# Hybrid attention and state-model layer: the tables of the state model move from POOL to DVE, and u is turned a block ahead

## The chip, the cores and the metric

One Trainium2 chip, 8 cores, one launch. Each core computes the outputs of its own 64 of the 512 latent tokens (with one neighbour on each side, 66 rows), and everything that needs all tokens (norms, keys, values, the state model) is computed on every core. The metric is the time of the slowest core in microseconds of the device, the median of several runs.

## The reference

```python
mod = silu(c) @ w_mod + b_mod                     # 6 x 1024, for latent tokens; the same with c_ctx
h   = modulate(rmsnorm(x, norm1_g), sh1, sc1)     # 512 x 1024; hc: 256 context tokens
cq, ckv, kr, u, gl = split(h @ w_in)              # 384, 256, 32, 512, 2048
q   = rope(rmsnorm(rmsnorm(cq) @ w_uq))           # 8 heads x 96
k, v = from rmsnorm(ckv) @ w_ukv, kr              # keys normed per head, rope
a   = softmax(q k^T / sqrt(96)) v  @ w_o_attn     # over 768 tokens
# state model: 32 groups x 64 complex states, 16 channels per group, forward and backward
lam_bar = exp(lam * dt);  b_bar = (lam_bar - 1) / lam * b
x_s = lam_bar * x_{s-1} + b_bar u_s               # both directions, started from the context tokens
y   = u * d_skip + Re(c x)
s   = glu(gelu(y) @ w_glu)
x   = x + g1 * ((sigmoid(ga) * a + sigmoid(gs) * s) @ w_out)
x   = x + g2 * conv_ffn(modulate(rmsnorm(x, norm2_g), sh2, sc2))   # 2816 hidden, width-3 conv
```

All arithmetic is fp32.

## The kernel before

Every engine has its own program, written out by hand in order, and they meet by semaphores. Nothing plans the order at run time: an instruction that waits holds up all that stand behind it on its engine.

**Weights.** They come as panels of up to 1 MB (128 x 2048) in the order of `STREAM`: 8 `mod1`, `ckv`, `kr`, 16 `mod2`, 2 `u`, 2 `cq`, `ukv`, 2 `uq`, 8 `gate`, 2 `wo`, then `glu`, `wout`, `up`, `down`. SP's queue loads them one by one; before each load it waits until the panel that was in the same slot is used. In the early ring of six slots `mod2` panels 2 to 15 go round in four, and `cq` 0 and 1 take the slots of `mod2` 12 and 13, `ukv` that of `mod2` 14, `uq` 0 that of `mod2` 15. The later panels use places in SBUF that the state model gives back (`LATE`, each with a semaphore and a count).

**Start.** TensorE makes the first 8 modulation panels (`mod1`); the other 16 (`mod2`) are made by DVE, one row product of 128 x 1024 with sum per half panel (L1183), with SiLU(c) in `c_row`. TensorE meanwhile does the key/value latents (L1631), the u products (`u_tile`), then `cq`, and then the twelve tiles of `ukv`. Tile t of `ukv` goes to bank t % 4, so tile 4 needs tile 0 read: by ScalarE (squares, key copy) and by DVE (`V`, L1081). DVE gets there after its `mod2` panels, the table `BP_[1]` and the norm of `cq`.

**Tables of the state model.** States come in four blocks (`NB` = 4) of 4 pairs of groups. A block needs: `BP_` (b_bar times powers of lam_bar, 4 tiles of 128 x 512, input side), `CP_` (c times powers, output side, 128 x 576 parts), `E` (powers by chunk, 96 chunks; `EE[0]` for blocks 0 and 1, `EE[1]` for 2 and 3, built by doubling in seven levels of six operations on 16 to 512 elements), a decay, and `bbd`, b_bar as diagonal blocks. POOL builds most of them: BP 0, E 0, BP 2, CP 0, then the norm and rope of q, E 1, CP 2, CP 3, BP 3. DVE builds BP 1 ahead of the cq norm and CP 1 between the `ukv` tiles.

**Attention.** After the norm of the keys (`k_ready`) TensorE turns q and, head by head, the keys (L1702) into banks 0 to 3; ScalarE and DVE copy them out (`kT`), and head h needs head h - 2 copied. Gate panels 5, 6, 7 stand between. Then scores, softmax and values, head by head.

**State model, per block b.** u is reordered into chunks: ScalarE makes `utok`, `utok_b` (`group_order`), TensorE turns them with a permutation (L1810, first direction 0, then 1), ScalarE copies them to `U_` and `Ub` (`chunks_of_u`). TensorE turns BP (L1780, `turn_bp`), which gives `Win_`. Input products U x Win go to banks 2 to 5 (L1829). DVE multiplies by E, adds, scans with the decay (L1419), multiplies back for the own window and writes `SBD` (`state_ready`). `kernels_of_chunks` (TensorE) and `chunk_kernels` (DVE, `Kf`) make the kernel inside a chunk, which goes through DRAM to `TTm`. `outputs` (L1761, L1765) sums states x CP and U x TTm, DVE turns it (`turn_outputs`, L1376). TensorE's order per block is: turn u, turn BP, kernels of block b + 1, input products, outputs of block b - 1. Before the first block come the turned attention output, BP 0 and the kernels of block 0, which DVE must have read (`kf_ready`) before u is turned, since both use banks 0 and 1.

**Rest.** `wo`, `glu`, `wout`, the norm, then 22 `up` panels with the convolution and 11 `down` panels, bound by TensorE.

Of the kernel before, what the change touches and what calls it, by code (L numbers as in the profile page):

```python
# [14 lines left out]
ACT = mybir.ActivationFunctionType  # L15
# [3 lines left out]
P = 128  # L19
# [44 lines left out]
LATE = ((197.375, "v_mm", 2), (113, "y_mm", 2), (181.25, "state_ready", 8), (122, "u_group", 3 * NB), (130, "u_group", 3 * NB),  # L64
        (97, "v_mm", 3), (168, "bp_T", 16), (138, "v_mm", 4), (189.375, "y_mm", 4), (105, "yown_ready", 2))
# [61 lines left out]
T_COLS = slice(384, 512)  # L127
# [87 lines left out]
def build(nc, a, out):  # L215
    ctx = ExitStack()
    with ctx:
# [19 lines left out]
        def small(name, shape, dt=F32):  # L237
# [78 lines left out]
        btmp = at("btmp", 155, [P, PB * 8 * GC])  # L316
# [32 lines left out]
        U_ = [at("U0", 147.125, [P, GB, NK]), at("U1", 8, [P, GB, NK])]  # L349
# [53 lines left out]
        bp_ready, bp1_ready, cp_ready, cp1_ready, e_ready, bbd_zero, bbd_ready = sems(  # L403
            "bp_ready bp1_ready cp_ready cp1_ready e_ready bbd_zero bbd_ready")
# [18 lines left out]

        def pool_tables(b):

            return 2 * max(b - 1, 0)
# [62 lines left out]
        def _(sp):  # L489
# [16 lines left out]
            sp.dma_start(c_row[:, :], a["c"].rearrange("(o n) -> o n", o=1).to_broadcast([P, D])).then_inc(c_in, 16)  # L506
# [4 lines left out]
            for n in range(1, N_LATE):  # L511
                if n == N_OF["u"][0]:
# [41 lines left out]
        def _(pool):  # L554
# [46 lines left out]
            for i in range(6):  # L601
                cmul(z(i + 1), z(i), z(i), tm)

# [20 lines left out]
            for d in range(2):  # L624
# [9 lines left out]
                ch.step(ts(im_, im_, -1.0))  # L634
# [9 lines left out]
            def bp_table(b):  # L644

                pairs = slice(PB * b, PB * b + PB)
                for d in range(2):
# [18 lines left out]
                    pool.wait_ge(bp_ready, pool_tables(b) + d + 1)  # L666

            def cp_table(b):

                pairs = slice(PB * b, PB * b + PB)  # L670
                for d in range(2):
# [14 lines left out]
                    pool.wait_ge(cp_ready, pool_tables(b) + d + 1)  # L686

            def e_table(h):
# [27 lines left out]
                pool.wait_ge(e_ready, h + 1)  # L716
# [12 lines left out]


# [17 lines left out]

            used(pool, last_of(RING_MID, N_LATE))
# [26 lines left out]
        def _(act):  # L776
# [6 lines left out]
            act.wait_ge(c_in, 16)  # L783
            act.activation(c_row[:, :], c_row[:, :], ACT.Silu).then_inc(c_row_ready, 1)
# [35 lines left out]

            act.wait_ge(gain1_ready, 2)
# [78 lines left out]
            def chunks_of_u(b, d):  # L900

                u_ = Ub if d else U_[b % 2]
                if d == 0 and b >= 2:
                    act.wait_ge(y_mm, b - 1)
# [16 lines left out]
            for i in range(H):  # L921
# [4 lines left out]
                if i + 1 < H:  # L926
                    exp(i + 1)
# [1074 lines left out]
```

## Time and profile before

| | |
|---|---|
| median of 3 runs | 458.93 us (458.61 to 459.37) |
| profiled execution | 458.7 us, its slowest core's span 456.9 us |
| spans of the cores | 451.8 to 456.9 us |
| mean granted TensorE clock, that core | 0.933 |
| busy: TensorE / DVE / ScalarE / POOL | 375.1 / 293.6 / 165.2 / 223.0 us |

The profile is of one execution, on the slowest core; its times are microseconds from the first instruction. Engines: PE is TensorE (PEld its weight loads), DVE is VectorE, ACT is ScalarE, POOL is GpSimd, SP is SyncE with the queue of weight loads. L12 is line 12 of the kernel. The granted clock is a share of 2.4 GHz; 0.5 is the lower of the two levels, 1.2 GHz. In a timeline each line has a start, a length and a group of like instructions; a bracket at its end says how long the engine stood idle before, and what released it.

### The profile page before, as it was taken

Reading aid. Unit: us, or ns where it says so; the run is one execution under the profiler, and the core shown is the slowest. Engines: PE = TensorE matmul, PEld = TensorE weight load, DVE = VectorE, ACT = ScalarE, POOL = GpSimd, SP = SyncE. Lnnn points to the kernel's source line nnn. Section 1 sums busy time; section 2 is a strip of 40 time slices with the busy share of each in tenths; the row PEclk is TensorE's granted clock in tenths of the full one; section 3 lists DMA queues with packets and bytes.
Section 4 is the critical chain, followed back from the end, with each engine's and each line's share of the span. In section 5 each row is a group of like instructions: output and inputs, shape, how many; then the busy total and the mean of one; then the engine's idle time right before and its main releaser. Section 6 shows DMA issues by size and latency. Waiting matters only on the chain.

```text
span 456.9 us, 6759 instructions; the slowest of 8 cores (451.8 to 456.9 us)
## 1 busy us (share of the span) xinstructions
PE 375.1 (82%) x2487; PEld 251.1 (55%) x2487; DVE 293.6 (64%) x644; ACT 165.2 (36%) x365; POOL 223.0 (49%) x258
## 2 busy tenths in 40 slices
PE   1058699999990799598986678789987999999995
PEld 0046477544450346375675657665355878888731
DVE  6740284999899999923652996887325466666511
ACT  2565220511120232024565426232133476566410
POOL 1193099999999998999989950111000000000000
PEclk9999789999996699989999587889999899999999
DMA  8999869989993016703802205189999999999200
GB/s 236 337 330 259 302 159 332 343 292 333 289 254 140 0 63 214 276 1 80 244 1 59 58 1 136 40 255 330 340 338 348 341 344 326 331 336 345 85 1 23
DMA packets 22979, 97.34 MB, mean 213 GB/s; under 512 B 3584, under 2 KB 9568, under 8 KB 12962
## 3 DMA queue, kind: packets, MB, share of 16 engines
q1 hardware_dynamic: 22002, 95.20, 65.6%
q10 hardware_dynamic: 944, 1.70, 1.0%
q8 instruction: 20, 0.33, 0.3%
q14 instruction: 13, 0.11, 0.1%
HBM read 94.57 MB, written 2.33 MB: 212 GB/s over the span
## 4 chain that ended last, share of the span: by engine, by line
PE 44%; DVE 9%; issue 2%; ACT 2%; DVEq 0%; ACTq 0%
PE ps L1537 26%; PE ps L1913 4%; PE ps L1713 2%; PE ps L1829 2%; PE ps L1780 2%; PE ps L1894 2%; DVE W L1419 2%; DVE W L1077 2%; PE ps L1702 1%; DVE tmpB L1077 1%; PE ps L1810 1%; PE ps L1761 1%; DVE tmpA L1077 1%; PE ps L1839 1%; PE ps L1722 1%
## 5 line engine op out<-in xcount | busy, mean ns | idle before, releaser
L1183 DVE SCALAR_TENSOR_TENSOR ring<-ring,c_row 128x1024 f32<-128x1024 f32 x32 | 50.0, 1583 | 9.9 <-DMA ring<-in_panels 9.4
L1085 DVE SCALAR_TENSOR_TENSOR cv<-ps,VEC,cv 128x64 f32<-128x64 f32 x88 | 23.0, 282 | 32.5 <-ACT cv L1048 30.9
L1537 PE MATMUL ps<-ring,h2T 128*67 128x256 f32 x176 | 42.2, 383 | 0.3 <-DVE ring_lo L482 0.3
L1537 PE MATMUL ps<-ring,xnT 128*128 128x512 f32 x96 | 41.5, 592 | 0.0
L1537 PE MATMUL ps<-ring,ckv 128*128 128x512 f32 x48 | 24.2, 663 | 14.2 <-DVE V L1081 14.2
L1537 PE MATMUL ps<-ring,hoT 128*66 128x256 f32 (+1 forms) x160 | 33.9, 370 | 0.0
L1579 PE MATMUL ps<-ring,cs 128*32 128x256 f32 x128 | 10.6, 455 | 25.7 <-DMA ring<-in_panels 24.9
L1537 PE MATMUL ps<-up_hi,h2T_hi 128*67 128x256 f32 x88 | 29.0, 330 | 2.9 <-DVE ring_lo L482 2.9
L1537 PEld LDWEIGHTS ps<-ring,xnT 128*128 128x128 f32 x96 | 18.2, 190 | 22.1 <-issue 22.0
L1537 PEld LDWEIGHTS ps<-ring,h2T 128*67 128x67 f32 x176 | 23.3, 141 | 10.9 <-issue 0.5
L638 POOL TENSOR_TENSOR pt<-E,zp 128x512 f32<-128x512 f32 (+5 forms) x28 | 28.7, 1024 | 0.0
L1537 PEld LDWEIGHTS ps<-ring,hoT 128*66 128x66 f32 x160 | 22.3, 140 | 11.1 <-issue 1.1
L763 POOL TENSOR_TENSOR gdiag<-ident,modb 128x1024 f32<-128x1024 f32 x2 | 5.3, 2654 | 45.5 <-PE ps L1810 26.7
L1631 PE MATMUL ps<-kvw,xnT 128*128 128x288 f32 x96 | 26.2, 439 | 1.6 <-DVE xnT L1082 1.6
L482 DVE TENSOR_TENSOR ring_lo<-ring,up_hi 128x1024 fp32r<-128x1024 f32 x22 | 26.6, 1218 | 0.0
L1537 PE MATMUL ps<-up_hi,h2T_lo 128*67 128x256 f32 x88 | 25.2, 286 | 0.0
L1537 PE MATMUL ps<-ring_lo,h2T_hi 128*67 128x256 f32 x88 | 25.0, 285 | 0.0
L1537 PEld LDWEIGHTS ps<-ring,ckv 128*128 128x128 f32 x48 | 9.9, 213 | 27.1 <-DVE V L1081 15.0
L1631 PEld LDWEIGHTS ps<-kvw,xnT 128*128 128x128 f32 x96 | 19.8, 207 | 7.6 <-issue 1.6
L1039 ACT ACTIVATE Usb<-ps,row_scale 67x256 f32<-67x256 f32 x22 | 10.3, 470 | 36.1 <-PE ps L1537 36.1
L476 ACT ACTIVATE up_hi<-ring 128x1024 fp32r<-128x1024 f32 x22 | 23.1, 1048 | 0.0
L638 POOL TENSOR_TENSOR E<-E,zp 128x512 f32<-128x512 f32 (+5 forms) x28 | 20.7, 741 | 2.2
(272 smaller groups left out, 883.8 us busy)
## 6 DMA issues: line engine op xcount, KB each, us to landing
ring<-in_panels SPq DMA_DIRECT2D x78, 1024.0 KB, 15.5
xall<-in_x SPq DMA_DIRECT2D x1, 2048.0 KB, 14.4
TTm<-kf_scratch SPq DMA_DIRECT2D x32, 64.0 KB, 2.6
u_scratch<-ust ACTq DMA_DIRECT2D x6, 256.0 KB, 9.3
ring<-in_panels SPq DMA_DIRECT2D x2, 768.0 KB, 11.1
ustage<-u_scratch SPq DMA_DIRECT2D x8, 192.0 KB, 4.7
ring<-in_panels SPq DMA_DIRECT2D x2, 576.0 KB, 11.2
xall<-in_ctx SPq DMA_DIRECT2D x1, 1024.0 KB, 16.9
```

The source lines that it names most:

```text
L476: act.activation(up_hi[f % 4][:, :], ring[SLOT[n]][:, PW // 2:], ACT.Copy).then_inc(up_hi_ready, 1)
L482: dve.tensor_tensor(ring_lo[SLOT[n]][:, PW // 2:], ring[SLOT[n]][:, PW // 2:], up_hi[f % 4][:, :].bitcast(F32), ALU.subtract).then_inc(up_ ...
L638: ch(pool.tensor_tensor(o_, x_.to_broadcast(shape), y_.to_broadcast(shape), ALU.mult))
L1039: act.activation(Usb[f % 3][:, :], own_bank("up", f)[0:ROWS + 1, 0:256], ACT.Identity, scale=row_scale[:, 0:1]).then_inc(up_read, 1)
L1077: return V_.tensor_tensor(o_, x_, y_, op)
L1085: return V_.scalar_tensor_tensor(out=o_, in0=x_, scalar=s, in1=y_, op0=op0, op1=op1)
L1183: ins = V_.scalar_tensor_tensor(out=w[:, i, :] if last else vjunk[:, :], in0=w[:, i, :], scalar=1.0, in1=c_[:, :], op0=ALU.mult, op1=ALU.m ...
L1419: ch(V_.tensor_tensor_scan(w, decays, w, 0.0, ALU.mult, ALU.add))
L1537: ins = pe.matmul(out_, w_, x_, start=(first and i == 0), stop=(last and i == len(wx) - 1))
L1579: ins = pe.matmul(bank[6 + p % 2][g:g + 32, 0:256], cs[:, k, :], w[:, k, :], start=k < 4, stop=k >= 4)
L1631: ins = pe.matmul(bank[t][:, 0:KVL + ROPE], xnT[:, k, P * t:P * t + P], kvw[:, k, :], start=k == 0, stop=k == KD - 1)
L1913: ins = pe.matmul(bank[4][OWN * half:OWN * half + OWN, :], actT[:, k, :], w[:, kk, 512 * half:512 * half + 512], start=k == 0, stop=k == K ...
```

## The change

- POOL no longer makes BP 0, E 0, BP 2 and CP 0. Until the key norm it only prepares powers (`zp`) and b_bar (`BB`) and does the q norm; E 1 waits for `k_ready`.
- DVE makes E 0, a level behind each of `mod2` panels 0 to 6; BP 0 and BP 1 in halves behind panels 7 to 14; and, behind the key norm and ahead of the copies of qT and kT, BP 2 and CP 0.
- `c_row` is loaded just ahead of the first `mod2` panel, and its SiLU stands behind the `mod1` rows on ScalarE.
- The kernels of chunks go to bank 6 instead of columns of banks 0 and 1; the attention output is turned into bank 7.
- u of a block is turned and copied before the outputs of the block before; there are three `U_`, the third in the place of E 0's first half, so its copy waits for `state_ready` 4.
- `LATE` has the place at 181.25 later and with another condition.

```diff
-            sp.dma_start(c_row[:, :], a["c"].rearrange("(o n) -> o n", o=1).to_broadcast([P, D])).then_inc(c_in, 16)
...
             for n in range(1, N_LATE):
+                if n == N_OF["mod2"][0]:
+                    sp.dma_start(c_row[:, :], a["c"].rearrange("(o n) -> o n", o=1).to_broadcast([P, D])).then_inc(c_in, 16)
...
# POOL
-            bp_table(0)
-            pool.wait_ge(mod1_T, MOD1_PE)
-            e_table(0)
-            pool.wait_ge(kv_done, LAT_TILES + U_TILES)
-            bp_table(2)
-            for i in range(3):
-                pool.wait_ge(u_out[i], 16 * (NT // 3))
-            cp_table(0)
...
+            pool.wait_ge(k_ready, 1)
             used(pool, last_of(RING_MID, N_LATE))
             used(pool, last_of(RING_MID + 1, N_LATE))
             e_table(1)
...
# DVE
+            def e_level(i):
...
+                ch(tt(e[0][:, :, :, new], e[0][:, :, :, old], zr, ALU.mult))
+                ch.step(tt(t1, e[1][:, :, :, old], zi, ALU.mult))
+                ch.step(tt(e[0][:, :, :, new], e[0][:, :, :, new], t1, ALU.subtract))
+                ch(tt(e[1][:, :, :, new], e[1][:, :, :, old], zr, ALU.mult))
+                ch.step(tt(t1, e[0][:, :, :, old], zi, ALU.mult))
+                ins = tt(e[1][:, :, :, new], e[1][:, :, :, new], t1, ALU.add)
...
+            def bp_half(b, d, r):
...
+                ch(tt(o_, bi if r else br, lr, ALU.mult))
+                ch.step(tt(t1, br if r else bi, li, ALU.mult))
+                ins = tt(o_, o_, t1, ALU.subtract if r else ALU.add)
...
             for q in range(9):
                 mod2_panel(q)
+                if q < 7:
+                    e_level(q)
+                if q == 7:
+                    V_.wait_ge(eD_ready, 1)
+                    V_.wait_ge(bb_ready, 2)
+                    bp_half(0, 0, 0)
+                if q == 8:
+                    bp_half(0, 0, 1)
...
             for q in range(9, 16):
                 mod2_panel(q)
+                if q < 11:
+                    bp_half(0, 1, q - 9)
+                elif q < 15:
+                    bp_half(1, (q - 11) // 2, (q - 11) % 2)
...
             ch.wait()
             V_.wait_ge(k_ready, 1)
+            for d in range(2):
+                for r in range(2):
+                    bp_half(2, d, r)
+            for i in range(3):
+                V_.wait_ge(u_out[i], 16 * (NT // 3))
+            for i in range(12):
+                cp_part(0, i)
+                ch.wait()
             for j in range(2):
                 V_.wait_ge(q_T, j + 1)
...
                 if b:
                     turn_outputs(b - 1)
-                if b + 1 < NB:
+                if b == 0:
+                    chunk_kernels(0)
+                elif b + 1 < NB:
                     chunk_kernels(b + 1)
...
+                if b == 0:
+                    chunk_kernels(1)
# ScalarE
+                if d == 0 and b == 2:
+                    act.wait_ge(state_ready, 4)
+                if d == 0 and b >= 3:
+                    act.wait_ge(y_mm, b - 2)
...
+            group_order(0, (0,))
+            chunks_of_u(0, 0)
+            windows(0)
+            chunks_of_u(0, 1)
+            act.wait_ge(o_T, 1)
...
# TensorE
+            pe.wait_ge(consts_in, 16 * 7)
+            turn_u(0, 0)
+            turn_bp(0)
+            turn_u(0, 1)
+            pe.wait_ge(o_evac, H)
+            products_of_u(0)
+            turn_attention()
+            kernels_of_chunks(0)
+            for b in range(NB):
+                if b + 1 < NB:
+                    turn_u(b + 1, 0)
+                    turn_u(b + 1, 1)
+                    kernels_of_chunks(b + 1)
                 if b:
                     outputs(b - 1)
+                if b + 1 < NB:
+                    turn_bp(b + 1)
+                    products_of_u(b + 1)
```

## Rows read from the trace of the kernel before

**Rows 1.** Timeline of PE, 124 to 215 us: start, length, group, idle before.
```profile
124.28 5.36 PE L1537 MATMUL ps<-ring,hoT 128*66 128x192 f32 x32
...
150.84 8.31 PE L1537 MATMUL ps<-ring,ckv 128*128 128x512 f32 x12 [14.16 <-DVE V L1081]
...
159.17 8.80 PE L1537 MATMUL ps<-ring,ckv 128*128 128x512 f32 x20
...
171.68 17.43 PE L1537 MATMUL ps<-ring,hoT 128*66 128x256 f32 x80
...
194.49 2.79 PE L1702 MATMUL ps<-ident,ksb 128*96 128x128 f32 x12 [4.92 <-DVE ksb L1077]
...
200.83 1.47 PE L1702 MATMUL ps<-ident,ksb 128*96 128x128 f32 x12
...
212.43 2.77 PE L1713 MATMUL ps<-kT,qT 96*66 96x384 f32 x8 [0.60 <-DVE kT L1336]
```

**Rows 2.** Timeline of DVE, modulation half panels and the key rsqrt.
```profile
74.33 1.30 DVE L1183 SCALAR_TENSOR_TENSOR ring<-ring,c_row 128x1024 f32<-128x1024 f32 x1 [7.42 <-DMA ring<-in_panels]
...
94.45 1.23 DVE L1183 SCALAR_TENSOR_TENSOR ring<-ring,c_row 128x1024 f32<-128x1024 f32 x1
...
99.30 0.18 DVE L1082 TENSOR_SCALAR stk<-stk 128x6 f32<-128x6 f32 x1
99.51 0.17 DVE L1082 TENSOR_SCALAR rl<-stk 128x6 int32<-128x6 int32 x1
```

**Rows 3.** Timeline of DVE, table BP 1, first value copy, end of q statistics.
```profile
124.54 0.68 DVE L1077 TENSOR_TENSOR BP<-BB,LP 128x512 f32<-128x512 f32 x1
125.14 1.53 DVE L1077 TENSOR_TENSOR btmp<-BB,LP 128x512 f32<-128x512 f32 x1
...
142.12 0.94 DVE L1077 TENSOR_TENSOR own_st<-own_st 66x1 f32<-66x1 f32 x1
...
150.31 0.47 DVE L1081 TENSOR_SCALAR V<-ps,rl 128x256 f32<-128x256 f32 x1
...
178.71 0.16 DVE L1085 SCALAR_TENSOR_TENSOR qst<-qst 66x8 f32<-66x8 f32 x1
```

**Rows 4.** Loads into the weight tiles, issue to landing, all 83.
```profile
DMA to landing us min/median/max: 4.8/14.8/31.9
```

**Rows 5.** Timeline of POOL, table E 1, levels of 16, 64, 128, 512 elements.
```profile
186.60 0.23 POOL L638 TENSOR_TENSOR E<-E,zp 128x16 f32<-128x16 f32 x1
...
194.63 0.30 POOL L638 TENSOR_TENSOR E<-E,zp 128x64 f32<-128x64 f32 x1
...
196.68 0.40 POOL L638 TENSOR_TENSOR E<-E,zp 128x128 f32<-128x128 f32 x1
...
203.60 1.05 POOL L638 TENSOR_TENSOR E<-E,zp 128x512 f32<-128x512 f32 x1
```

**Rows 6.** Timeline of DVE, first operation of each state block.
```profile
249.70 0.96 DVE L1077 TENSOR_TENSOR W<-ps,E 128x768 f32<-128x768 f32 x1 [8.51 <-PE ps L1829]
...
269.72 0.96 DVE L1077 TENSOR_TENSOR W<-ps,E 128x768 f32<-128x768 f32 x1
...
287.58 0.96 DVE L1077 TENSOR_TENSOR W<-ps,E 128x768 f32<-128x768 f32 x1 [5.41 <-PE ps L1829]
...
302.45 0.96 DVE L1077 TENSOR_TENSOR W<-ps,E 128x768 f32<-128x768 f32 x1 [1.35 <-PE ps L1829]
```

**Rows 7.** Timeline of PE, state model: BP 0, kernels of block 1, outputs 3.
```profile
235.40 1.91 PE L1780 MATMUL ps<-ident,BP 128*128 128x128 f32 x16
...
244.33 2.46 PE L1537 MATMUL ps<-CP,bbd 128*32 128x128 f32 x32 [0.63 <-ACT Ub L907]
...
313.64 1.06 PE L1761 MATMUL ps<-CP,SBD 128*10 128x128 f32 x32
```

**Rows 8.** Busy time by engine in one stretch, clock, DMA share and GB/s.
```profile
254.20:261.30 7.10, 6.43 (x33) 5.83 (x33) 7.07 (x4) 3.75 (x7) 6.94 (x4) 0.50 0.45 92
```

**Rows 9.** Timeline of ACT, copies of u of block 0.
```profile
241.83 0.87 ACT L907 ACTIVATE U<-ps 128x384 f32<-128x384 f32 x2 [1.23 <-PE ps L1810]
```

More of the change, by code:

```diff
@@ L1216, in _ @@
             V_.wait_ge(c_row_ready, 1)
+            V_.wait_ge(zp_ready, 1)
+            E = EE[0]
+            ch(V_.memset(E[:, :, 0, :, 0:1], 1.0))
+            ch.step(V_.memset(E[:, :, 1, :, 0:1], 0.0))
+            def e_level(i):
+                at_ = 1 << i
+                n = min(at_, NK - at_)
+                e = [E[:, :, r] for r in range(2)]
+                sh = [P, 2, 8, n]
+                zr, zi = (zp[:, i, r, 0:16].rearrange("p (b x) -> p b x", b=2)[:, :, :, None].to_broadcast(sh) for r in range(2))
+                t1 = btmp[:, 0:16 * n].rearrange("p (b x k) -> p b x k", b=2, x=8)
+                new, old = slice(at_, at_ + n), slice(0, n)
+                ch(tt(e[0][:, :, :, new], e[0][:, :, :, old], zr, ALU.mult))
[4 more added lines that the diff above has]
+                ins = tt(e[1][:, :, :, new], e[1][:, :, :, new], t1, ALU.add)
+                if at_ + n == NK:
+                    ins.then_inc(eD_ready, 1)
+                else:
+                    ch.step(ins)
@@ new lines, in bp_half @@
+            def bp_half(b, d, r):
+                pr, sh = slice(PB * b, PB * b + PB), [P, PB, 8, GC]
+                br, bi = (BB[:, s, d, pr, None, :].to_broadcast(sh) for s in range(2))
+                turns = [LP[:, s, 0:9, :].rearrange("p q (d m) -> p d m q", d=2)[:, d, pr, :] for s in range(2)]
+                lr, li = ((v[:, :, 0:8] if d == 0 else v[:, :, ::-1][:, :, 1:9])[:, :, :, None].to_broadcast(sh) for v in turns)
+                o_ = BP_[b][:, r, d].rearrange("p m (q c) -> p m q c", c=GC)
+                t1 = btmp[:, 0:512].rearrange("p (m q c) -> p m q c", m=PB, c=GC)
+                ch(tt(o_, bi if r else br, lr, ALU.mult))
+                ch.step(tt(t1, br if r else bi, li, ALU.mult))
+                ins = tt(o_, o_, t1, ALU.subtract if r else ALU.add)
+                if r:
+                    ins.then_inc(bpD_ready, 1)
+                    V_.wait_ge(bpD_ready, 2 * b + d + 1)
+                else:
+                    ch.step(ins)
@@ L1743, in _, with turn_attention @@
             weigh_values(H - 1)
-            pe.wait_ge(o_evac, H)
-            for k in range(4):
-                ins = pe.transpose(bank[0][:, ROWS * k:ROWS * k + ROWS], otok[:, P * k:P * k + P], ident[0:ROWS, 0:ROWS])
-            ins.then_inc(o_T, 1)
+            def turn_attention():
+                for k in range(4):
+                    ins = pe.transpose(bank[7][:, ROWS * k:ROWS * k + ROWS], otok[:, P * k:P * k + P], ident[0:ROWS, 0:ROWS])
+                ins.then_inc(o_T, 1)
             def outputs(b):
```

167 lines of the change are left out of this document (73 added, 94 removed).

## The prediction

> **What bounds the kernel now.** I read the table of waits first, for the long gaps of TensorE, and then the timeline of each engine around every gap. Three stretches matter.
>
> (1) The key and value products. TensorE finishes the u products, runs cq at 124.28 and the first four tiles of ukv, and then stands 14.16 us until DVE copies the first value tile at 150.31 [rows 1, 3]. DVE is late: behind its modulation panels the input table of block 1 keeps it from 124.54 to 142.12, and the cq norm until 150.31. Both are stretched by POOL, which builds tables at the same time: the first of the twelve table operations is followed after 0.60 us by the next, while all twelve average 17.58 / 12 = 1.47 us [rows 3]. The panels suffer too: four half panels with POOL on 16-element work take 4.85 us (1.21 each) [rows 2].
>
> (2) After the key norm TensorE turns the keys, heads 0 and 1 at 194.49 (4.92 us of waiting before them), then gate panel 5, then head 2 at 200.83. The scores start at 212.43 [rows 1]. DVE has nothing else in its way there, it copies qT and kT as they come.
>
> (3) The state model, from 235.40 to the last output products at 313.64 [rows 7]. DVE does a block in 20.0 us when POOL still works (249.70 to 269.72), and in 302.45 to 313.64 = 11.2 us alone; it waits 8.51, 5.41 and 1.35 us for the input products [rows 6]. Behind this stage TensorE is the bound to the end, with weights loaded well ahead; a shift here is a shift of the end.
>
> **The change in stretch 1.** POOL's last table work is the turning of B; after that it is silent until the q norm. DVE takes over: seven levels of E (six operations each) behind panels 0 to 6, and eight half tables of BP (three operations each, blocks 0 and 1) behind panels 7 to 14. The load of c_row behind the first weights moves no byte that lies ahead of panel 2, and the SiLU on ScalarE falls in its wait for gain1, so panel 2 is still there at 74.3 [rows 2] and what the start wins ends in that wait. Levels 0 and 1 lie in the same wait (7.42 us).
> From 74.3, until panel 14 is done: 13 panels at 2.43 us (31.6), E levels 2 to 6, seven halves, the key rsqrt (2.3, as at 99.30 to 101.6). A small dependent operation costs 0.21 us [rows 2], one of 512 elements 0.60 if it follows freely and about 0.71 if it waits for its forerunner (its duration of 0.68 [rows 3] and the signal). A half is then 0.60 + 0.71 + 0.71 = 2.0 us, and the five levels (64, 128, 256, 512, 512 elements) 1.3 + 1.6 + 2.5 + 4.0 + 4.0 = 13.4. Sum: 74.3 + 31.6 + 13.4 + 14.1 + 2.3 = 135.7.
> This matters beyond DVE, since cq takes the ring slots of panels 12 and 13, and ukv that of panel 14. So the cq weights are loaded only after about 127 and TensorE, ready near 123, now waits for them. The ukv weights land 4.8 us [rows 4] after 135.7, at 140.5. DVE ends panel 15 at 140.2 and the cq norm, some 12 small operations and one of 384 without POOL, at 143.7: early enough, as TensorE has to do four tiles first. Then TensorE bounds: 48 products at 8.64 / 20 = 0.432 us [rows 1] are 20.7, the turns of cq 0.3, uq 3.9 (167.8 to 171.7), and 1.5 for a clock that has not come back (0 to 3.0): uq ends at 166.9 instead of 171.7.
> From there to the finished keys it was 194.5 - 171.7 = 22.8 us. Of this the q statistics ended at 178.87 [rows 3], 7.2 us in; without table work on POOL that is 1.3 + about 2.1 = 3.4. The other 15.6 stay, since POOL's q norm still runs against them. Keys at 166.9 + 18.9 = 185.8, 8.7 earlier (bounds 7 and 10.5).
>
> **Stretch 2, where it is given back.** Behind the key norm and ahead of the qT and kT copies DVE now makes BP of block 2 (4 x 2.0 = 8.1 us) and CP of block 0, twelve operations of 576 elements that each wait, 0.78 us by the 512-element rows: 9.3. That is 17.4 us with no contention, in a place where DVE had nothing in its way. The transposes of head 2 need the copy of head 0, so TensorE turns heads 0 and 1, does gate panel 5, and stands. POOL starts E of blocks 2 and 3 at the same moment. Its ops go one against one with DVE's 24, and its first 24 are the small levels, 16 to 128 elements, 0.23 to 0.40 us [rows 5]. At 512 against 512 DVE lost 1.47 - 0.67 = 0.80 us to a POOL operation of 1.05 [rows 3, 5], so a POOL operation costs DVE its length less 0.25: almost nothing up to 64 elements, 0.15 at 128. I take 1.5 us (bounds 0 and 4.9, the latter if POOL gets further). DVE is free at 185.8 + 18.9 = 204.7, head 2 starts 1.3 later at 206.0.
> Then the clock. After its 14.16 us gap TensorE did 12 products in 8.15 us that cost 5.18 at full clock, 3.0 lost [rows 1]; the gap here is 15 us, so 3.0 again (1.5 to 3). The rest is 212.43 - 200.83 = 11.6, as before. Scores at 206.0 + 11.6 + 3.0 = 220.6, 8.2 later than before. For the group order that ScalarE now does inside attention I allow 0.3: attention ends 8.5 later.
>
> **Stretch 3, in times of the kernel before, from the end of attention.** Turning u and BP ahead of everything, with kernels of chunks in a bank of their own, takes out of the way: the attention transpose, the kernels of block 0 and DVE's reading of them. TensorE turns u (0.6, less than half of the 1.91 for sixteen wider turns of BP), BP (1.8) and u again, ScalarE copies 0.87 us twice behind them [rows 7, 9], and the products take 2.8: block 0's input is ready near 241.6 instead of 249.6 [rows 6]. DVE works on it against POOL (same tables of block 3 as before), so the stretched 20.0 us stay, plus 1.6 for the kernels of blocks 0 and 1: state 0 at 263.2 (was 269.7).
> Now a new wait. U of block 2 lies in the E table of block 0, so ScalarE may copy it only after state 0. Behind that copy in TensorE's order are the second turn of u, the kernels of block 2 and outputs 0: 0.6 + 2.46 + two halves of 1.2 = 5.4 us at full clock, up to 8.4 at the lower level. TensorE has stood about 6 us by then, and before it ran the stretch 254.2 to 261.3 at clock 0.50, 1.2 GHz [rows 7, 8]. DVE wants outputs 0 at 266.7 and gets them near 272. State 1 comes at 281, 1.2 us ahead of before. From there the old idle time is gone: blocks 2 and 3 take 12.2 (with the kernels of a block) and 11.2 with about 1 us of waiting, end 305.5 instead of 313.64. The gain is 8.1; it is 11.4 if TensorE stays at full clock, 6.2 if outputs 1 are also late.
>
> **Sum.** -8.7 + 16.9 + 0.3 - 8.1 = +0.4 us. The profiled execution took 458.7 us (span 456.9), 0.2 below the median 458.93; 459.3 is the forecast against that median.
>
> **Rivals.**
> *The state model gains all it can* (27%). TensorE, now denser, keeps 2.4 GHz: 3.3 us more there, and 1.5 less in the restart at head 2. 459.3 - 4.8 = 454.5. For it: its work in this stage comes closer together, and its mean clock was 0.933 over the span. Against it: after the gaps of 14.16 and 4.92 us, and in the stretch shown of this stage, the work ran slow [rows 1, 8]. It decides from about 1.3 us of gain over the forecast, where the kernel turns measurably faster than before.
> *POOL takes more from DVE behind the key norm* (15%). If each POOL operation blocked DVE for its whole length, 24 of them (12 of about 0.25, 6 of 0.30, 6 of 0.40 [rows 5]) would add 7.2 us rather than 1.5, and the time would be 465.0. Against it: at 512 elements 0.25 us of each pair overlapped.
> The Trainium skill states this rule (SBUF — State Buffer, Who interferes with whom): a VectorE instruction with two SBUF inputs and a GpSimd instruction that reads SBUF exclude each other for the whole instruction. By that rule the sum would be 465.0, by the pair measured here 459.3.
> *The panels pace the weights more than I think* (8%). If levels and halves run 5 us longer, or the loads of cq and ukv land in the usual 14.8 us instead of 4.8, the keys are as late as before and the whole change costs: 466.
>
> **Chances.** The forecast's own case has 50%, with 456.5 to 462. A measurement of this kernel can tell about 0.2% (0.9 us) from no change. Of the forecast's case 12 points fall below that, 15 within, 23 above; the first rival gives 25 faster and 2 same; the others 22 slower and 1 same. Faster 0.37, same 0.18, slower 0.45. The range, 454 to 465, leaves out about 2 in 10, at the far ends of both sides; with every bound at its good or bad end at once the sum would be 451 or 467.
>
> **What would show it.** In the profile after: DVE half panels of 1.2 us from 74 on; TensorE idle before cq (about 8 us) and before ukv, released by DMA; the value copy no longer the releaser; keys ready near 186; then DVE in one block of some 19 us and TensorE idle 13 to 15 us before head 2, released by the kT copy; scores near 220. In the state model, DVE waiting about 5 us in block 1 for the transposed outputs, and the last output product about 70 us behind the end of attention (78 before). Wrong would be: keys later than 190, DVE operations there at 1.4 us, or no wait in block 1.

## The result and the profile after

The changed kernel takes 463.75 us (median of 4 executions, 463.17 to 471.77) against 459.15 us (458.61 to 459.79) for the kernel before, run beside it on the same chip. The ratio is 1.0095, with a 95% interval of 1.0075 to 1.0116: slower by 4.4 us, more than the 0.2% that can be told from no change. Forecast were 459.3 us, 454 to 465, with slower as the likeliest of the three signs (0.45). The profiled execution took 463.17 us; its slowest core is 3, with a span of 461.3 (before: core 0, 456.9). Ratios leave disturbed executions out, medians do not, so where the two differ the ratio is to be read.

The page of the changed kernel, its first part and the rows of DVE and POOL in 40 slices of 11.5 us:

```profile
span 461.3 us, 6776 instructions; the slowest of 8 cores (454.5 to 461.3 us)
PE 367.9 (80%) x2487; PEld 244.6 (53%) x2487; DVE 300.2 (65%) x724; ACT 163.9 (36%) x365; POOL 122.4 (27%) x179
...
DVE  6740653999997879992574993998324466666511
...
POOL 1193090000000006599988991100100000000000
```

POOL's row shows the change at once: nothing in slices 7 to 15 (69 to 173 us), where it built tables before. Its row was then:

```profile
POOL 1193099999999998999989950111000000000000
```

Its busy time falls from 223.0 to 122.4 us, DVE's rises only from 293.6 to 300.2. So the work moved to DVE cost DVE little more in sum than the contention had. Where it stands is what counts. The timeline of PE (start, length, group, idle before and its releaser), to be held against [rows 1]:

```profile
133.76 7.28 PE L1585 MATMUL ps<-ring,hoT 128*66 128x192 f32 x32 [15.07 <-DMA ring<-in_panels]
143.39 13.98 PE L1585 MATMUL ps<-ring,ckv 128*128 128x512 f32 x28 [2.35 <-DMA ring<-in_panels]
157.39 8.80 PE L1585 MATMUL ps<-ring,ckv 128*128 128x512 f32 x20
...
169.90 17.43 PE L1585 MATMUL ps<-ring,hoT 128*66 128x256 f32 x80
...
188.60 1.52 PE L1750 MATMUL ps<-ident,ksb 128*96 128x128 f32 x12 [0.82 <-DVE ksb L1074]
...
208.13 2.77 PE L1750 MATMUL ps<-ident,ksb 128*96 128x128 f32 x12 [14.55 <-DVE kT L1378]
...
221.72 2.77 PE L1761 MATMUL ps<-kT,qT 96*66 96x384 f32 x8 [0.60 <-DVE kT L1378]
```

The 14.16 us that TensorE stood behind DVE's first value copy are gone. In their place it waits 15.07 us for DMA ahead of the own latents (cq) and 2.35 us ahead of ukv, since the weights of cq and ukv take the places that the modulation panels give back. So uq ends only 1.8 us earlier (at 169.90, before 171.68). The keys come 5.9 us earlier, at 188.60 instead of 194.49: the other 4.1 us are gained behind uq, most of them because the q statistics, with no table work on POOL beside them, end 3.4 us behind it instead of 7.2. Then head 2 waits 14.55 us for the copies of head 0, where it had no wait, and the scores are 9.3 us late. Behind the attention the timeline of DVE answers to [rows 6], here around the blocks 0 and 1 of the state model:

```profile
251.08 0.96 DVE L1074 TENSOR_TENSOR W<-ps,E 128x768 f32<-128x768 f32 x1 [4.43 <-PE ps L1870]
...
259.97 5.36 DVE L1465 TENSOR_TENSOR_SCAN W<-decay,W 128x768 f32<-128x768 f32 x2
...
270.15 4.81 DVE L1074 TENSOR_TENSOR SBD<-tmpA,tmpB 64x80 f32<-64x80 f32 x4
...
286.08 0.45 DVE L1418 STREAM_TRANSPOSE yturn<-ps 128x256 f32<-128x256 f32 x1 [7.53 <-PE ps L1815]
...
289.14 3.41 DVE L1465 TENSOR_TENSOR_SCAN W<-decay,W 128x768 f32<-128x768 f32 x2
...
293.58 1.04 DVE L1074 TENSOR_TENSOR SBD<-tmpA,tmpB 64x80 f32<-64x80 f32 x4
```

State 0 is at 274.96, state 1 at 294.62, and outputs 3 begin at 318.05. That is 74.1 us behind the end of attention (243.92); before it was 79.0 (233.05 + 1.60 = 234.65, to 313.64 in [rows 7]). Sum on the slowest cores: keys -5.9, keys to scores +15.2, attention 0, state model -4.9, tail 0 (143.3 us behind the last state in both): +4.4.

Why outputs 0 come late in block 1 stands in ScalarE's own order:

```profile
275.00 0.22 ACT L943 ACTIVATE decay<-r 128x8 f32<-128x8 f32 x1 [11.36 <-DVE SBD L1074]
275.11 0.91 ACT L945 ACTIVATE decay<-r 128x380 f32<-128x380 f32 x2
275.93 0.84 ACT L930 ACTIVATE bbd<-BB 64x256 f32<-64x256 f32 x2
276.79 0.87 ACT L896 ACTIVATE U<-ps 128x384 f32<-128x384 f32 x2
278.72 1.13 ACT L896 ACTIVATE Ub<-ps 128x384 f32<-128x384 f32 x2 [1.05 <-PE ps L1856]
```

ScalarE stands 11.36 us for state 0, then makes the decays of block 1 and the diagonal blocks of block 2, and only then the copy of U for which TensorE's queue stands.

### The profile page after: what moved, and what is told of

Same layout as the page of the kernel before. It is cut to its first block, busy times and chain, and to the rows that moved or that the text cites. A ratio compares the mean times of both kernels' runs of the same rounds, so it can differ in the third digit from the quotient of the medians.

```text
span 461.3 us, 6776 instructions; the slowest of 8 cores (454.5 to 461.3 us)
## 1 busy us (share of the span) xinstructions
PE 367.9 (80%) x2487; PEld 244.6 (53%) x2487; DVE 300.2 (65%) x724; ACT 163.9 (36%) x365; POOL 122.4 (27%) x179
## 3 DMA queue, kind: packets, MB, share of 16 engines
HBM read 94.57 MB, written 2.33 MB: 210 GB/s over the span
## 4 chain that ended last, share of the span: by engine, by line
PE 48%; DVE 29%; DMA 7%; issue 6%; SPq 5%; ACT 3%; DVEq 0%; ACTq 0%
PE ps L1585 32%; DVE ring L1180 6%; DMA ring<-in_panels 4%; PE ps L1971 4%; DVE BP L1074 3%; DVE btmp L1074 3%; DMA xall<-in_x 3%; PE ps L1761 2%; DVE E L1074 2%; PE ps L1952 2%; SPq L518 2%; SPq L499 2%; DVE W L1465 2%; PE ps L1811 2%; PE ps L1646 1%
## 5 line engine op out<-in xcount | busy, mean ns | idle before, releaser
L1180 DVE SCALAR_TENSOR_TENSOR ring<-ring,c_row 128x1024 f32<-128x1024 f32 x32 | 39.8, 1245 | 13.7 <-DMA ring<-in_panels 12.7
L1585 PE MATMUL ps<-ring,hoT 128*66 128x256 f32 (+1 forms) x160 | 36.2, 387 | 15.1 <-DMA ring<-in_panels 15.1
L1585 PEld LDWEIGHTS ps<-ring,hoT 128*66 128x66 f32 x160 | 23.3, 148 | 27.6 <-issue 16.8
L1585 PEld LDWEIGHTS ps<-ring,xnT 128*128 128x128 f32 x96 | 18.2, 190 | 22.1 <-issue 22.0
L562 POOL TENSOR_TENSOR qsb<-qsb,qst 66x768 f32<-66x768 f32 x1 | 1.5, 1540 | 104.2 <-DVE qst L1082 104.2
L1679 PE MATMUL ps<-kvw,xnT 128*128 128x288 f32 x96 | 25.2, 427 | 1.6 <-DVE xnT L1079 1.6
L1585 PE MATMUL ps<-ring,ckv 128*128 128x512 f32 x48 | 22.8, 634 | 2.4 <-DMA ring<-in_panels 2.4
L1750 PE MATMUL ps<-ident,ksb 128*96 128x128 f32 x48 | 7.2, 311 | 15.4 <-DVE kT L1378 14.6
L1971 PE MATMUL ps<-ring,actT 128*64 128x512 f32 x88 | 19.3, 595 | 0.0
L1585 PEld LDWEIGHTS ps<-ring,ckv 128*128 128x128 f32 x48 | 9.6, 202 | 14.3 <-issue 11.4
## 6 DMA issues: line engine op xcount, KB each, us to landing
xall<-in_x SPq DMA_DIRECT2D x1, 2048.0 KB, 13.5
```

The lines of the kernel that those rows point to most:

```text
L1180: ins = V_.scalar_tensor_tensor(out=w[:, i, :] if last else vjunk[:, :], in0=w[:, i, :], scalar=1.0, in1=c_[:, :], op0=ALU.mult, op1=ALU.m ...
L1585: ins = pe.matmul(out_, w_, x_, start=(first and i == 0), stop=(last and i == len(wx) - 1))
L1679: ins = pe.matmul(bank[t][:, 0:KVL + ROPE], xnT[:, k, P * t:P * t + P], kvw[:, k, :], start=k == 0, stop=k == KD - 1)
L1971: ins = pe.matmul(bank[4][OWN * half:OWN * half + OWN, :], actT[:, k, :], w[:, kk, 512 * half:512 * half + 512], start=k == 0, stop=k == K ...
```

## The experiments

All twelve start from the changed kernel; each ratio is against the kernel before, on the same chip. The stages are read from the timelines of PE and DVE of each run's slowest core, as above: the start on panel 2 (DVE's first half panel of it, which the landing releases), keys (first transposes of ksb), from there to the scores, the attention, from the end of the last weighted values to the last state (the end of the last SBD group), and the span behind that. Panel 2 lands at another time on every core and in every run, so keys are to be compared by their distance from it. In us:

```
kernel           panel 2   keys   to scores  attention  to state 3  behind it  ratio
before             74.3   194.5     17.9       22.2        78.9      143.3   1
after              76.6   188.6     33.1       22.2        74.1      143.3   1.0095
e_state_only       73.2   194.3     19.4       22.2        74.0      143.2   0.9882
e_no_block         77.3   190.3     16.4       22.2        73.9      143.2   0.9756
e_pool_ukv         78.6   197.2     18.3       22.2        74.4      141.7   0.9937
e_spread           77.0   190.6     21.6       22.2        85.4      143.3   1.0125
e_gaps             76.6   188.4     17.6       22.3        80.5      143.0   0.9895
e_u2_own           78.4   189.6     33.1       22.2        68.0      144.6   0.9969
e_both             78.7   197.2     18.4       22.2        69.1      143.3   0.9769
e_spread_u2        77.3   189.1     21.6       27.1        78.4      143.1   1.0024
e_gaps_u2          76.8   186.9     17.6       22.3        80.0      144.6   0.9869
e_state_u2         77.3   194.7     18.1       22.2        68.0      141.6   0.9707
e_halves_behind    76.8   189.0     33.4       22.2        75.1      144.6   1.0096
e_crow_first       76.6   188.8     33.3       22.2        74.1      143.3   1.0071
```

**The state-model half alone.** Tables made as before, c_row first, the new order of the state model kept.

```diff
+            bp_table(0)
+            pool.wait_ge(mod1_T, MOD1_PE)
+            e_table(0)
...
+            bp_table(2)
...
+            cp_table(0)
...
-                if q < 7:
-                    e_level(q)
```

> Only the state-model part of the change: the tables are made as in the kernel before (BP 0, E 0, BP 2, CP 0 on GpSimd from 70 us on, BP 1 on VectorE in one piece behind the panels) and the row of c is loaded first, but the state model is in the new order, with its own PSUM bank and the turned chunks a block ahead. Theory A (the change's two halves are separate: the tables' new places cost 9.3 us up to the scores, the new order gives 4.9 us behind the attention): keys at 194, head 2 about 6.3 us later, attention as before, end at 458.9 less 4.9: 454 us (452.5 to 455.5). Rival B (the new order's gain comes from GpSimd having E 1, CP 2 and CP 3 done at other times, so that without the tables' part it isn't there): 457.5 to 459.5 us.

Measured: 454.85 us, ratio 0.9882 (0.9860 to 0.9905). Theory A holds: with the tables where they were, the new order gives 4.9 us in the state model (78.9 to 74.0) and 5.4 us by the ratio, and the tables' new places make of this gain a loss of 4.4.

**The block behind the key norm left out.**

```diff
-            for d in range(2):
-                for r in range(2):
-                    bp_half(2, d, r)
...
-                cp_part(0, i)
...
+                    pool.memset(BP_[2][:, r, d], 0.0).then_inc(zero_made, 1)
...
+                    pool.memset(CP_[0][:, r, d], 0.0).then_inc(zero_made, 1)
```

> The changed kernel with the making of BP 2 and CP 0 left out of the computation: both tables are filled with zeros by GpSimd behind the last modulation panel (8 fills), and VectorE has nothing between the key norm and the heads. Theory A (the block's own price is the 14.55 us of head 2's wait less the 0.8 to 1 us that remains of it, and only what meets GpSimd later is given back): attention ends 13 us earlier and the whole is at 451.5 us (449.5 to 454). Rival B (the stages behind give back half or more of it, because GpSimd's CP 3 and BP 3 then stand beside state blocks 0 and 1): 455 to 459 us.

Measured: 449.74 us, ratio 0.9756 (0.9711 to 0.9800). This kernel leaves the two tables out; GpSimd fills them with zeros between 143.6 and 147.8 us. In its stages only one thing moves by more than 2 us: keys to scores 16.4 instead of 33.1 us. The block costs 16.7 us there and 15.6 us by the ratios, and nothing behind it gives anything back: the state model takes 73.9 as against 74.1. Rival B falls.

**The block given to GpSimd beside the key and value products.**

```diff
+            pool.wait_ge(mod2_used, 16)
+            pool.wait_ge(kv_done, LAT_TILES + U_TILES)
+            bp_table(2)
...
+            cp_table(0)
```

> The changed kernel, with BP 2 and CP 0 (24 operations) given back to GpSimd, but behind the last modulation panel (about 138 us): they run beside the key and value products instead of beside the panels, and VectorE has nothing between the key norm and the attention heads. Theory A (the 14.55 us that TensorE waits for head 2's keys are this block and nothing else, and what stands behind moves with them): head 2's keys are turned about 6.3 us behind the first ones, as before the change, so at 195 in place of 208; GpSimd needs about 34 us (CP 3 and BP 3 take 17.1 each) and is done at 172 to 174, just in time for its query norm; the keys may come up to 2 us later because both engines read SBUF there. The whole ends 11 to 13 us earlier: 451 us (449 to 454). Rival B (the wait only uncovers another one, GpSimd's query norm or the state model's start, so the wait of head 2 is not worth its length): 458 to 464 us. Rival C (contention beside the key and value products gives most of it back, the keys over 5 us later): 455 to 458 us.

Measured: 456.76 us, ratio 0.9937 (0.9915 to 0.9960): rival C. The wait of head 2 is gone (keys to scores 18.3), but the keys come 8.6 us later than with the change. Of these 2.0 us are panel 2, which landed at 78.60 on this run's slowest core and at 76.59 on that of the change; from there to the keys it is 118.6 us instead of 112.0, so the contention costs 6.5. The two timelines of DVE show where. First the changed kernel, POOL idle:

```profile
143.10 0.17 DVE L1082 SCALAR_TENSOR_TENSOR gain<-modb,VEC 128x8 f32<-128x8 f32 x1
...
144.49 0.15 DVE L1074 TENSOR_TENSOR own_st<-own_st 66x1 f32<-66x1 f32 x1
144.68 0.34 DVE L1082 SCALAR_TENSOR_TENSOR own_st<-own_st 66x1 f32<-66x1 f32 x2
...
147.53 0.48 DVE L1078 TENSOR_SCALAR V<-ps,rl 128x256 f32<-128x256 f32 x1 [1.67 <-ACT ksb L854]
...
150.24 0.75 DVE L1074 TENSOR_TENSOR dtmp<-CT,LP 128x576 f32<-128x576 f32 x1
```

Then the experiment, with POOL making BP 2:

```profile
145.00 1.09 DVE L1089 SCALAR_TENSOR_TENSOR gain<-modb,VEC 128x8 f32<-128x8 f32 x1
...
148.71 0.95 DVE L1081 TENSOR_TENSOR own_st<-own_st 66x1 f32<-66x1 f32 x1
149.69 1.21 DVE L1089 SCALAR_TENSOR_TENSOR own_st<-own_st 66x1 f32<-66x1 f32 x2
...
153.36 0.47 DVE L1085 TENSOR_SCALAR V<-ps,rl 128x256 f32<-128x256 f32 x1
...
156.16 1.10 DVE L1081 TENSOR_TENSOR dtmp<-CT,LP 128x576 f32<-128x576 f32 x1
```

An operation on one element per partition, 0.15 us alone, takes up to 1.1 us, about the length of a GpSimd operation beside it (1.10 to 1.27). The chain of the cq norm grows from 2.8 us (143.10 to 145.86) to 8.4 (145.00 to 153.36), and the similar chain of the q statistics from 2.7 to 6.4. The value copies, which read PSUM, keep their 0.47. The Trainium skill (SBUF — State Buffer, Who interferes with whom) says that a VectorE instruction which uses the shared port pair and a GpSimd one exclude each other entirely; these small operations agree.

**The block spread over the gaps, GpSimd helping.**

```diff
             for h in range(H):
...
+                for half in {1: (0, 1), 3: (2,), 5: (3,)}.get(h, ()):
+                    bp_half(2, half // 2, half % 2)
...
+            cp_table(0)
             e_table(1)
```

> The changed kernel without its block behind the key norm, and without giving it to GpSimd beside the key and value products, where it met VectorE's small operations. BP 2 is made by VectorE in its idle gaps between the turned heads (two quarters behind head 1, one behind heads 3 and 5; 4.1 and 2.1 us into gaps of 5.4 and 3.7 us), CP 0 by GpSimd behind the key norm, ahead of E 1. Theory A (the block costs its 14.55 us of wait because it stands in one piece ahead of the heads; the small operations of the norms stand behind a GpSimd operation each when the two meet): the keys come at 188 to 189 as with the change, head 2 about 6.3 us behind them, at 195, TensorE waits for no later head over 0.5 us, and the end comes 12 to 13 us earlier: 451 us (449 to 453.5). Rival B (E 1, now 16 us later, holds the decays of block 0, which wait for it, or CP 3 and BP 3 come late for block 3): 455 to 459 us. Rival C (the block is worth no more than where GpSimd did it beside the products): 456 to 458 us.

Measured: 464.97 us, ratio 1.0125 (1.0090 to 1.0161), outside all three. Up to the end of attention it behaves nearly as A said: keys to scores are 11.5 us shorter, though TensorE waits 2.33 us ahead of one later pair of heads and 1.62 us ahead of the scores, where A allowed 0.5. Then the state model takes 11.3 us more than with the change. In its DVE timeline, block 1, against POOL's of the same time:

```profile
277.58 0.45 DVE L1414 STREAM_TRANSPOSE yturn<-ps 128x256 f32<-128x256 f32 x1 [7.70 <-PE ps L1811]
...
278.79 2.04 DVE L1077 TENSOR_TENSOR W<-W,tmpA 128x768 f32<-128x768 f32 x1
280.75 1.86 DVE L1077 TENSOR_TENSOR W<-W,tmpB 128x768 f32<-128x768 f32 x1
282.64 5.22 DVE L1461 TENSOR_TENSOR_SCAN W<-decay,W 128x768 f32<-128x768 f32 x2
```

```profile
280.09 1.70 POOL L637 TENSOR_TENSOR BP<-BB,LP 128x512 f32<-128x512 f32 x1
281.75 1.81 POOL L637 TENSOR_TENSOR pt<-BB,LP 128x512 f32<-128x512 f32 x1
283.65 2.60 POOL L659 TENSOR_TENSOR BP<-BP,pt 128x512 f32<-128x512 f32 x1
```

The two sums of products (W with tmpA and tmpB) take 2.04 and 1.86 us instead of 0.95, the scans 5.22 instead of 3.41. State block 1 lasts 28.1 us (266.3 to 294.4), with the change 19.7. Rival B had GpSimd's lateness right and its form wrong: no engine waits for CP 3 or BP 3, they arrive in time and slow DVE down. The pieces in the gaps suffered as well: most took 1.6 to 1.9 us beside CP 0, where 0.69 is their time alone.

**The same pieces, GpSimd untouched.**

```diff
+                for i in {1: range(7), 3: range(7, 12)}.get(h, ()):
+                    cp_part(0, i)
+                    ch.wait()
+                for i in {5: range(5), 7: range(5, 6)}.get(h, ()):
+                    bp2_step(i // 3, i % 3, dtmp[:, 0:512])
...
+            for i in range(6, 12):
+                bp2_step(i // 3, i % 3, W[:, 0].rearrange("p d m k -> p (d m k)")[:, 0:512])
```

> The changed kernel with the same 24 operations of BP 2 and CP 0 on VectorE, and GpSimd's work untouched, but cut into pieces: CP 0 and a half of BP 2 in VectorE's idle gaps between the turned heads (7, 5, 5 and 1 operations behind heads 1, 3, 5 and 7), the other half behind its two copies of the windows, where it waits 4.43 us for the first products. Theory A (the block costs because it stands in one piece ahead of the heads, and the gain of taking it away was lost in the spread version only because GpSimd's tables, 16 us later, met VectorE in state block 1): head 2 at 195 to 196, attention's end 11 to 13 us earlier, GpSimd done with BP 3 at about 275, so state block 1 costs at most 2 us more than with the change; the end at 452 us (450 to 455). Rival B (the state model 12 us earlier meets GpSimd's CP 3 and BP 3 in both its first blocks, whoever makes BP 2 and CP 0): 456 to 460 us. Rival C (pieces do not fit the gaps and delay the heads): attention's end less than 9 us earlier.

Measured: 454.80 us, ratio 0.9895 (0.9864 to 0.9925), at the upper end of A. Keys to scores fall to 17.6 us, so 18 operations fit the gaps. The last six do not: behind the window copies they meet CP 2 and CP 3 on GpSimd.

```profile
230.91 1.83 DVE L1074 TENSOR_TENSOR BP<-BB,LP 128x512 f32<-128x512 f32 x1
232.77 1.59 DVE L1074 TENSOR_TENSOR W<-BB,LP 128x512 f32<-128x512 f32 x1
234.40 1.59 DVE L1074 TENSOR_TENSOR BP<-BP,W 128x512 f32<-128x512 f32 x1
...
241.08 0.96 DVE L1074 TENSOR_TENSOR W<-ps,E 128x768 f32<-128x768 f32 x1
```

Six operations that take 4.2 us alone took 10.2, where 4.4 us of idle time were to be had, so block 0 began 5.7 us late.

**The chunks of u of block 2 in a place of their own.**

```diff
-        U_ = [at(f"U{i}", kb, [P, GB, NK]) for i, kb in enumerate((147.125, 8, 180.25))]
+        U_ = [at(f"U{i}", kb, [P, GB, NK]) for i, kb in enumerate((147.125, 8, 193.375))]
...
-                    act.wait_ge(state_ready, 4)
+                    act.wait_ge(v_mm, 1)
...
                 chunks_of_u(b + 1, 1)
+                if b == 1:
+                    decays(1)
```

> The changed kernel, with the forward chunks of u of block 2 in a place of their own (193.375 kb), so that ScalarE's copy waits for the first products and no longer for state 0, and with ScalarE's decays of block 1 behind both copies of block 2. Theory A (the 7.53 us that VectorE waits in block 1 for outputs 0 come from TensorE's queue: the copy of u for block 2 begins only when state 0 is there, and the turn of u, the chunk kernels and outputs 0 stand behind it): outputs 0 follow state 0 within about 2 us, VectorE's wait falls from 7.5 to below 2.5, and the end comes 4 to 6 us earlier: 459 us (457.5 to 460.5). Rival B (VectorE's second part of block 1 would wait anyway, for decays 1, which need state 0 too, or for ScalarE): at most 1.5 us: 462 to 464 us.

Measured: 458.35 us, ratio 0.9969 (0.9948 to 0.9990): A. DVE's wait falls from 7.53 to 1.00 us, and the state model takes 68.0 us instead of 74.1. The edit does two things, it gives u its own place and puts the decays of block 1, which wait for state 0 as well, behind both copies; what either gives alone was not run. The line of the wait:

```profile
280.48 0.45 DVE L1421 STREAM_TRANSPOSE yturn<-ps 128x256 f32<-128x256 f32 x1 [1.00 <-PE ps L1818]
```

**Combinations.** First the place of u together with the block on GpSimd.

> The two edits together: BP 2 and CP 0 on GpSimd beside the key and value products, and the chunks of u of block 2 in a place of their own. Theory A: they stand in different stages and add up: 463.7 less 12 less 5 is 447 us (444 to 450). Rival B: with the attention 12 us earlier GpSimd's CP 2, CP 3 and BP 3 or the late weight panels become late and take the second gain: 450 to 453 us.

Measured: 448.87 us, ratio 0.9769 (0.9748 to 0.9790). That is in A's range, but by other terms than A's: it took 12 us for the block, and the run above gave 7. Against the changed kernel the parts alone gave 1.6% and 1.3%, together 3.2%: they add, and the 0.3% left over is within what the four intervals leave open.

> The same with the chunks of u of block 2 in their own place. Theory A (stages add): 451 less the 5.4 us that this place gave alone: 445.5 us (443.5 to 448.5). Rival B (GpSimd's tables for blocks 2 and 3 come late once the state model is faster): 450 us or more, with a wait of TensorE for CP or BP in blocks 2 and 3.

Measured: 460.25 us, ratio 1.0024 (0.9999 to 1.0050): B's size, but no engine waits for a table. The state model takes 78.4 us, with the SBD operations at 5.12 and 5.55 us in blocks 0 and 1 (1.04 alone): again contention. On the slowest core a second cost is added. Its attention lasts 27.1 us instead of 22.2, since TensorE, which had waited 2.32 and 3.00 us for DVE's copies, runs the first scores at a granted clock of 0.50, the lower level. The line gives start and end, the length, the busy time of PE, PEld, DVE, ACT and POOL, and then the clock, the DMA share and GB/s:

```profile
210.70:223.00 12.30, 12.30 (x40) 6.08 (x41) 4.20 (x10) 3.64 (x8) 10.96 (x27) 0.50 0.90 289
```

Core 5, with 22.2 us of attention and waits of 2.32 and 1.61 us, has a state model of 81.1 us and ends only 0.9 us earlier.

> The same with the chunks of u of block 2 in their own place. Theory A: 452 less 5.4, less what BP 3 on GpSimd takes back in block 1, whose second part now begins at about 268, 7 us ahead of the end of BP 3: 448 us (445.5 to 450.5). Rival B (GpSimd's tables take nearly all of it back): 451 to 455 us.

Measured: 454.19 us, ratio 0.9869 (0.9838 to 0.9901). B: the 5 us of the place of u shrink to less than the two intervals can tell apart. DVE's wait in block 1 is 0.99 us, but the block, entered at 263.2 instead of 275.9, now runs beside BP 3 and takes 19.5 us, where e_u2_own takes 13.1.

> The state-model part alone (tables as in the kernel before, row of c first), with the chunks of u of block 2 in their own place. Theory A (the wait in block 1 is the same there, and GpSimd is done with BP 3 at 269, ahead of its second part): 454.9 less 5.4 is 449.5 us (448 to 451). Rival B (the place only helps where GpSimd's tables stand as in the change): 453 to 455 us.

The edit is that of e_state_only and that of e_u2_own. Measured: median 453.52 us, ratio 0.9707 (0.9667 to 0.9747); the profiled execution has a span of 444.7. It is the fastest of all by its ratio: 13.5 us under the kernel before, 17.8 under the change. The gain over e_state_only is 8.0 us by the ratios, more than the 5.4 of A. Of the 8.4 us between the two profiled spans 6.0 stand in the state model; 1.6 behind it and 0.8 ahead of it have no cause that these runs settle. Behind the state model the eight cores of the changed kernel alone differ by more, 141.6 to 144.6 us.

**Two small parts of the change.**

```diff
             for q in range(9):
                 mod2_panel(q)
...
-                    bp_half(0, 0, 0)
...
-                elif q < 15:
-                    bp_half(1, (q - 11) // 2, (q - 11) % 2)
...
+            for b in range(2):
+                for d in range(2):
+                    for r in range(2):
+                        bp_half(b, d, r)
```

> The changed kernel with the eight quarters of BP 0 and BP 1 moved from between panels 7 to 14 to behind panel 15 (E 0's steps stay between panels 0 to 6). Theory A (TensorE waits 15.1 us ahead of the own latent products and 2.4 us ahead of the key and value products for weights whose places the modulation panels give back, so panels done sooner bring the weights sooner): panel 15 is done at about 126 to 130 in place of 142.8, the latent product starts up to 8 us earlier, VectorE then makes its 16.6 us of quarters, so its first V stays at 146 to 147 and only TensorE gains; the keys are 0 to 2 us earlier: 462.5 us (460.5 to 464). Rival B (the products' start sets the keys, VectorE has time left in their stage): 457 to 460 us. Rival C (VectorE's quarters behind the last panel become the wait ahead of its first V): 464 to 468 us.

Measured: 462.95 us, ratio 1.0096 (1.0068 to 1.0124), no different from the change, as A said. TensorE gains at first (ukv starts at 138.01 instead of 143.39), DVE does not: its first V comes at 149.19 instead of 147.53, later than the 146 to 147 of A, and TensorE waits 4.67 us for it, which is rival C's wait. It costs no more than the wait for weights that it replaces: the keys come at 189.0 and 188.6.

```diff
             sp.dma_start(VEC[:, :], a["vectors"]).then_inc(vec_in, 16)
+            sp.dma_start(c_row[:, :], a["c"].rearrange("(o n) -> o n", o=1).to_broadcast([P, D])).then_inc(c_in, 16)
             load(0)
```

> The changed kernel with the row of c loaded ahead of the first panel again and its SiLU at its old place. Theory A (what that move wins at the start, 4.8 us in the key and value latents, is lost in TensorE's wait for the weights behind the modulation panels): TensorE's wait ahead of the own latents is about 5 us shorter, and the keys come within 0.5 us of where they are: 463.7 us (462.5 to 465). Rival B (the move keeps the row of c and the panels of the second modulation close together in the queue, so panel 2 lands 2.3 us later than it did; undone, it lands at 74.3): 461 to 462 us. Rival C (the start's win is passed on): 467 to 469 us.

Measured: 462.78 us, ratio 1.0071 (1.0043 to 1.0098). A: TensorE's wait ahead of the own latents is 8.47 us instead of 15.07, and they start at 133.92 instead of 133.76. What the move of c_row wins at the start ends in that wait. Panel 2 lands no earlier either (73.8 to 76.6 us on the seven cores that wait for it; 70.8 to 76.7 with the change).

## Why the prediction was nearly right, and where it was not

The main mechanisms came as forecast: a wait for DMA in the place of the wait for DVE, the block ahead of head 2, the wait in block 1. Two terms of the sum were mis-sized, both the same way, 6.0 us in all (keys 2.8, state model 3.2), and both lie outside the bounds that they had been given. Two others came out 2.0 us better than forecast. So the slowest core's +4.4 us stands where +0.4 was forecast.

Part of the hit is luck. The forecast's own case had 456.5 to 462 us, and 463.75 lies above it; the measured time is inside 454 to 465 because the range was wide enough for the rivals, and because of those 2.0 us. Of the 0.45 for slower, 22 points stood on the second and third rival, and neither came.

- *Keys: -8.7 forecast (bounds 7 and 10.5), -5.9 measured.* The working from panel 2 on holds to 0.7 us: a half panel 1.23 us (1.21), a half table 2.1 (2.0), panel 14 done 61.7 us behind panel 2 (61.4), uq's end 93.3 (92.6), keys 112.0 (111.5). A slip of 0.1 in it costs nothing: 3.4 + 15.6 is 19.0, not 18.9. TensorE was ready for cq at 118.7 and not near 123, so its wait there was 15.07 us instead of about 8; the weights set that start, so this cost nothing either. The step that failed is "panel 2 is still there at 74.3". On the core that became the slowest it was there at 76.59:

```profile
76.59 1.23 DVE L1180 SCALAR_TENSOR_TENSOR ring<-ring,c_row 128x1024 f32<-128x1024 f32 x1 [12.53 <-DMA ring<-in_panels]
```

Over the eight cores the start on panel 2 did not move (median 74.2 before, 74.3 after). The forecast took one core's for the slowest core's. The cores had differed as much before (69.8 to 75.5), and their keys came at 192.2 to 194.5 all the same. With the change the keys of every core come 109.9 to 112.0 us behind its panel 2, at 181.5 to 188.6, and the two cores with the latest panel, 3 and 5, are the two slowest. The move of c_row is not the cause, as the experiment showed. What evened the keys out before is not shown: in e_state_only, with the tables where they were, they spread from 191.8 to 196.1.
- *Keys to scores: +16.9 forecast, +15.2 measured.* Block of 18.9 us: 18.2 (188.65 to 206.89); wait of head 2: 14.55. Leaving the block out shows it to be worth 16.7 us. The second rival, that each GpSimd operation costs its whole length, would have made the block over 24 us. It did not come: E 1's first steps are short, and they waited for DVE rather than DVE for them (0.65 us each instead of 0.23). Of the restart the forecast took 3.0 us; head 2 to scores took 13.6 instead of 11.6, so 2.0.
- *Attention: +0.3 forecast, 0 measured.* 22.2 us in both.
- *State model: -8.1 forecast (bounds 6.2 and 11.4), -4.9 measured.* In times behind the end of attention: input of block 0 at 7.2 (7.0 forecast), state 0 at 31.0 (28.6), state 1 at 50.7 (46.4), outputs 3 at 74.1 (70.9). So the stretched 20.0 us plus 1.6 for block 0 were 23.9. Most of the 2.3 us more are the four SBD operations, which took 4.81 us beside BP 3, where they had taken 2.94 before and take 1.04 in the last block, with POOL idle; and one operation of the chunk kernels took 1.25 us beside CP 3 instead of 0.28. And the wait in block 1, foreseen with its place and cause at 5 us, was 7.5. The forecast had the copy of U begin with state 0; the decays of block 1 and the diagonal blocks stand ahead of it in ScalarE's order and take 1.8 us. The experiment e_u2_own shows that the wait is what was said: with the copy no longer behind state 0 the stage takes 6.1 us less.
- *The first rival* (state model gains all it can, 454.5) needed TensorE at full clock there. Its granted clock is higher than before, 0.86 of full speed over 250 to 300 us against 0.80 in the same stretch behind the attention (240.7 to 290.7), but it is not full, and behind the wait of 11.36 us, from 276 to 283, it is 0.50. *The third* (panels pace the weights) fell: cq and ukv started within 2.9 us of the forecast. Its price was also wrong: with the keys as late as before, the forecast's own terms give 459.3 + 8.7 = 468.0 and not 466.

## What to carry to other kernels

VectorE and GpSimd slowed each other in every stretch shown here in which both built tables or ran small operations on SBUF, so for this work they were hardly two engines: ask of a moved table not which engine is free, but in which stretch the other has neither a chain of small operations nor a critical one. Here the same 24 operations cost, against the kernel without them and by the ratios, 15.6 us in one piece ahead of the heads, 8.3 us on GpSimd beside two norm chains, and 6.4 us in pieces; each to 2 or 3 us, so the last two are not told apart. By the stages the pieces cost 1.2 us up to the scores and 6.6 us where a quarter of them met GpSimd. Where the path hangs on one landing, take it from the core that has it last. And when a buffer is reused to turn work a block ahead, read the whole queue of the engine that fills it: the wait was for state 0, and two unrelated items stood between.

## What the hardware showed that was not expected

- A tiny DVE operation pays most beside GpSimd: 0.15 us alone, up to 1.1 beside operations of 1.1 to 1.3 us. Long ones pay less in proportion: in e_gaps a DVE operation of 512 elements (0.69 alone) and one of 576 on GpSimd (1.2 to 1.4 alone) pass in pairs of 1.69 us, so about 0.28 us of each pair overlap. By the rule of the Trainium skill (SBUF — State Buffer, Who interferes with whom) nothing would overlap; at this length it differs from the measurement, and the measurement decides.
- The contention works both ways: GpSimd's steps of 16 elements took 0.65 us beside DVE's table operations and 0.23 alone [rows 5].
- The landing of the same panel differs by up to 6 us between the cores of one execution (70.8 to 76.7 us with the change, 69.8 to 75.5 before).
